# Loading scan and FFN rows inside the preceding sweep, holding w2 behind the last y, and using the first weights piece by piece

## The edit

The first two loads of the scan's rows (`hS_in`) are issued in the last step of the retention sweep. The first two loads of the FFN's rows (`hTC_in`, two transposes by DMA each) are issued inside the last two tiles of the scan, with another wait and the two buffers swapped. The loads of `w2` wait for the last transpose of y. Each piece of the k and v weights has its own semaphore; VectorE scales a piece when it has landed, and the first k and v projections wait piece by piece. `w_out` and the first part of `w_ff1` are loaded three pieces to a group of the scan instead of two. `sums(0)` comes after the fourth unit of its group.

```diff
--- before.py
+++ after.py
...
     hTC = [ca([T, 8, 256], BF16) for _ in range(2)]
+    hTC = [hTC[1], hTC[0]]
     w1hi = ca([T, 6, D_FF], BF16)
...
+            def hS_in(g):
+                if g >= 2:
...
+                else:
+
+                    sp.wait_ge(s("xn"), NT)
+                every_other(sp, "hn_out", g)
+                sp.dma_start(out=hS[g % 2].rearrange("p k t -> p (k t)"), in_=hnT_d[g * T:(g + 1) * T, :]).then_inc(s(f"hS_in{g % 2}"), 16)
...
+                if t == NT - 1:
+
+                    hS_in(0)
+                    hS_in(1)
                 if t - 1 >= NP:
                     y_transpose(t - 1 - NP)
...
-            for k in range(2):
-                sp.wait_ge(s(f"hn_out{k}"), 16 * ((NPAIR - k + 1) // 2))
-            sp.wait_ge(s("xn"), NT)
...
-            hS_in(0)
-            hS_in(1)
             y_transpose(NF - 1)
             yr_out(NF - 1)
...
-                    sp.wait_ge(s("y_own_ps"), 2 * NF)
+                    sp.wait_ge(s("ring_ps"), ringZ(NT - 3 + 2 * p, 1) + 1)
...
                     hS_in(g + 2)
+                if f >= NF - 2 and NF >= 8:
+                    hTC_in(f - NF + 2)
             hb_out(NF - 3)
             xo_in(NF - 1)
             ys_transpose(NF - 1)
             ho_out(NF - 2)
-            hTC_in(0)
             hb_out(NF - 2)
             ho_out(NF - 1)
             hb_out(NF - 1)
-            hTC_in(1)
+            if NF < 8:
+                hTC_in(0)
+                hTC_in(1)
...
             for kc in range(8):
-                wr_part(kc, 1024, "wk_in")
+                wr_part(kc, 1024, f"wk_w2_in{kc}")
...
-                wr_part(kc, 2048, "wv_in")
+                wr_part(kc, 2048, f"wv_w1_in{kc}")
...
-            perm = -(-24 // NPP)
+            perm = -(-20 // (NPP // 2))
...
             y_rstd(NF - 1)
+
+            every_other(pool, "ysT", NF - 1)
             for i in range(8):
-                pool.dma_start(out=w2[:, 4 * i:4 * i + 4, :], in_=w2_d[4 * i * T:(4 * i + 4) * T, :].rearrange("(k p) d -> p k d", p=T)).then_inc(s(f"w2_in{i}"), 16)
+                pool.dma_start(out=w2[:, 4 * i:4 * i + 4, :], in_=w2_d[4 * i * T:(4 * i + 4) * T, :].rearrange("(k p) d -> p k d", p=T)).then_inc(s(f"wk_w2_in{i}"), 16)
...
-                if (t == 0 or t == NP) and i == 0:
+                if t == NP and i == 0:
                     pe.wait_ge(s("wR"), {"k": 8, "v": 16, "q": 24, "g": 32}[name])
...
                 for kc in range(8):
+                    if t == 0 and i == 0:
+
+                        pe.wait_ge(s("wR"), {"k": 0, "v": 8}[name] + kc + 1)
...
-                sums(g2)
+                if g2 >= 1:
+                    sums(g2)
                 conv(g2, 0)
                 unit(g2, 2)
                 conv(g2, 1)
                 unit(g2, 3)
+                if g2 == 0:
+                    sums(0)
                 conv(g2, 2)
...
-                dve.wait_ge(s("wk_in"), 16 * 8)
+                dve.wait_ge(s(f"wk_w2_in{kc}"), 16)
                 rows_by(wR[:, kc, 1024:2048], kc, "wR")
             for kc in range(8):
-                dve.wait_ge(s("wv_in"), 16 * 8)
+                dve.wait_ge(s(f"wv_w1_in{kc}"), 16)
                 rows_by(wR[:, kc, 2048:3072], kc, "wR")
```

More of the change, by code:

```diff
@@ L359, in yr_out @@
                 sp.dma_start(out=yrT_d[f * T:(f + 1) * T, :], in_=yT[f % 2][:]).then_inc(s(f"yr_out{f % 2}"), 16)
+            def hS_in(g):
+                if g >= 2:
+                    if g - 2 == NPP - 1:
+                        sp.wait_ge(s("edge_ps"), 1)
+                    if g - 2 < NPP:
+                        sp.wait_ge(s("ring_ps"), ringU(g - 2, 5) + 1)
+                    else:
+                        sp.wait_ge(s("ring_ps"), ringZ(2 * (g - 2), 1) + 1)
+                    sp.wait_ge(s("dt_ps"), g - 1)
+                else:
+                    sp.wait_ge(s("xn"), NT)
+                every_other(sp, "hn_out", g)
+                sp.dma_start(out=hS[g % 2].rearrange("p k t -> p (k t)"), in_=hnT_d[g * T:(g + 1) * T, :]).then_inc(s(f"hS_in{g % 2}"), 16)
             x_in(0)
@@ L758, in _ @@
             for i in range(6):
-                pool.dma_start(out=w1hi[:, i, :], in_=w1_d[(2 + i) * T:(3 + i) * T, :]).then_inc(s(f"w1hi_in{i}"), 16)
+                pool.dma_start(out=w1hi[:, i, :], in_=w1_d[(2 + i) * T:(3 + i) * T, :]).then_inc(s(f"wv_w1_in{i}"), 16)
             y_rstd(NF - 1)
+            every_other(pool, "ysT", NF - 1)
             for i in range(8):
-                pool.dma_start(out=w2[:, 4 * i:4 * i + 4, :], in_=w2_d[4 * i * T:(4 * i + 4) * T, :].rearrange("(k p) d -> p k d", p=T)).then_inc(s(f"w2_in{i}"), 16)
+                pool.dma_start(out=w2[:, 4 * i:4 * i + 4, :], in_=w2_d[4 * i * T:(4 * i + 4) * T, :].rearrange("(k p) d -> p k d", p=T)).then_inc(s(f"wk_w2_in{i}"), 16)
             ho_root(NF - 2)
@@ L1186, in _ @@
                                 if p == 0 and fc % 4 == 0:
-                                    pe.wait_ge(s(f"w2_in{fc // 4}"), 16)
+                                    pe.wait_ge(s(f"wk_w2_in{fc // 4}"), 32)
                             last = pe.matmul(bank(4 + 2 * j + nb), lhsT=uT[:, fc, j * T:(j + 1) * T], rhs=w2[:, fc, nb * 512:(nb + 1) * 512],
@@ L1728, in _ @@
             for k in range(6):
-                dve.wait_ge(s(f"w1hi_in{k}"), 16)
+                dve.wait_ge(s(f"wv_w1_in{k}"), 32)
                 rows_by(w1hi[:, k, :], 26 + k, "w1hi")
```

## The computation

```python
def reference(x, ...):
    h = concat([zeros(PAD), meta_tokens, x])        # (4, 8256, 1024)
    hn = rmsnorm(h, norm1_w)
    q, k, v, g, z, xbc, dt = split(hn @ w_in)       # 1024 -> 7184 columns
    y_ret = retention(rope(q), rope(k), v, g)       # 8 heads of 128, chunks of 64, recurrent state
    y_ssd = ssd(silu(conv4(xbc)), dt, z)            # 16 heads of 64, state 128, gated group norm
    h = h + concat([y_ret, y_ssd]) @ w_out          # 2048 -> 1024
    u = rmsnorm(h, norm2_w) @ w_ff1                 # 1024 -> 4096
    h = h + square(relu(u)) @ w_ff2                 # 4096 -> 1024
    return rmsnorm(h, final_norm_w)
```

## The kernel as it stood

| | |
|---|---|
| time, median of 3 runs (lowest, highest) | 3154.63 us (2972.19, 3417.96) |
| profiled execution: its time | 2975.15 us |
| profiled execution: span of the slowest core | 2973.5 us |
| TensorE busy | 2784.1 us (94%) |
| VectorE, ScalarE, GpSimd busy | 42%, 42%, 38% |
| the chain that ended last | TensorE 86%, DMA 5%, VectorE 3% |

### Its profile

The page is one execution under the profiler, slowest core; times in us unless marked ns, Lnnn a source line. Parts: engine busy times, 40 slices in busy tenths (PEclk is TensorE's granted clock), DMA queues, the critical chain, the costliest instruction groups (busy, mean ns, idle before and its releaser), DMA issues.

```text
span 2973.5 us, 60904 instructions; the slowest of 8 cores (2956.8 to 2973.5 us)
## 1 busy us (share of the span) xinstructions
PE 2784.1 (94%) x20189; PEld 1832.3 (62%) x20416; DVE 1248.2 (42%) x2081; ACT 1238.9 (42%) x2273; POOL 1133.1 (38%) x1464
## 2 busy tenths in 40 slices
PE   4999999999969899999999999994999999999998
PEld 2444444555557778766677776662766766766765
DVE  4334677667635455544444444452222212212221
ACT  2344333443346666666666666661212212212211
POOL 4877778888823222444443444432000000000000
PEclk9999999999989999999999999997999999999999
DMA  8966666667535543445544554439111111211110
GB/s 154 204 165 160 134 126 136 151 140 148 115 69 99 102 87 72 90 111 122 121 109 113 118 122 113 118 86 297 37 37 51 57 41 49 54 43 48 53 43 22
DMA packets 402719, 306.11 MB, mean 103 GB/s; under 512 B 333168, under 2 KB 341488, under 8 KB 401136
## 3 DMA queue, kind: packets, MB, share of 16 engines
q1 hardware_dynamic: 385104, 251.82, 34.0%
q0 software_dynamic: 17312, 50.37, 9.8%
HBM read 189.44 MB, written 82.31 MB: 91 GB/s over the span
## 4 chain that ended last, share of the span: by engine, by line
PE 86%; DMA 5%; DVE 3%; issue 2%; ACT 2%; SPq 1%; POOL 1%; DVEq 0%; POOLq 0%; ACTq 0%
PE ps L812 20%; PE ps L1174 15%; PE ps L1188 15%; PE ps L900 11%; PE ps L1032 7%; PE ps L923 6%; PE ps L910 4%; DMA arena<-aux 2%; PE ps L969 1%; PE ps L971 1%; PE ps L852 1%; DMA arena<-w_in 1%; DMA arena<-arena 1%; DMA arena<-hb_scr 1%; SPq L476 1%
## 5 line engine op out<-in xcount | busy, mean ns | idle before, releaser
L812 PE MATMUL ps<-arena 128*128 128x512 bf16 x3019 | 688.4, 382 | 45.9 <-DVE arena L1437 23.4
L812 PEld LDWEIGHTS ps<-arena 128*128 128x128 bf16 x3104 | 300.2, 98 | 393.8 <-issue 58.6
L1174 PE MATMUL ps<-arena 128*128 128x256 bf16 x4096 | 452.3, 273 | 13.0 <-DMA arena<-hb_scr 13.0
L1188 PE MATMUL ps<-arena 128*128 128x512 bf16 x2000 | 439.5, 379 | 2.5
L1174 PEld LDWEIGHTS ps<-arena 128*128 128x128 bf16 x4096 | 402.0, 98 | 64.3 <-issue 13.5
L900 PE MATMUL ps<-arena 128*128 128x256 bf16 x3680 | 440.3, 274 | 0.9
L560 POOL TENSOR_SCALAR st<-st 128x1 f32<-128x1 f32 (+2 forms) x193 | 45.7, 237 | 997.6 <-ACT arena L1419 874.2
L900 PEld LDWEIGHTS ps<-arena 128*128 128x128 bf16 x3680 | 358.5, 98 | 52.4
L1427 ACT ACTIVATE arena<-ps 128x512 bf16<-128x512 f32 x256 | 152.8, 597 | 477.3 <-PE ps L1174 475.6
L1188 PEld LDWEIGHTS ps<-arena 128*128 128x128 bf16 x2048 | 200.4, 98 | 238.2
L585 POOL TENSOR_TENSOR arena<-arena 128x512 bf16<-128x512 f32 x194 | 245.7, 1278 | 123.7 <-DVE arena L1466 122.7
(11 more groups left out here) (130 smaller groups left out, 3549.6 us busy)
## 6 DMA issues: line engine op xcount, KB each, us to landing
arena<-xin SPq DMA_DIRECT2D x97, 512.0 KB, 6.0
hnT_scr<-arena SPq DMA_DIRECT2D x33, 512.0 KB, 4.6
arena<-hnT_scr SPq DMA_DIRECT2D x33, 512.0 KB, 3.7
hm_scr<-arena SPq DMA_DIRECT2D x32, 512.0 KB, 4.0
arena<-hm_scr SPq DMA_DIRECT2D x32, 512.0 KB, 5.3
out<-arena SPq DMA_DIRECT2D x32, 512.0 KB, 2.9
w_scr<-w_ff POOLq DMA_DIRECT2D x56, 256.0 KB, 5.5
arena<-w_scr POOLq DMA_DIRECT2D x14, 1024.0 KB, 25.2
```

The costliest lines, as they stand in the source:

```text
L812: last = pe.matmul(bank(n % 3), lhsT=hnT[pair(t) % 2][:, kc, j:j + T], rhs=wR[:, kc, c0:c0 + 512], start=(kc == 0), stop=(kc == 7))
L1174: last = pe.matmul(bank(k % 4)[:, j * 256:(j + 1) * 256], lhsT=w1(kc)[:, c0:c0 + T], rhs=hTC[p % 2][:, kc, :], start=(kc == 0), stop=(kc = ...
L1188: last = pe.matmul(bank(4 + 2 * j + nb), lhsT=uT[:, fc, j * T:(j + 1) * T], rhs=w2[:, fc, nb * 512:(nb + 1) * 512], start=(fc == 0), stop= ...
```

## A guess before measuring

TensorE is busy for 94 per cent of the span, so only three joins can win. Terms: 11 + 10 + 8 + 3 - 2 = 30 us off 2972, so 2942 us, 8 times in 10 between 2922 and 2964.

## Measured

New time over old: 0.9943, so faster.

| | before | changed |
|---|---|---|
| time, median of 7 runs each on one chip | 2975.11 us | 2958.22 us |
| ratio of the times, 95% interval | | 0.9943 [0.9919, 0.9966] |
| span, median of the eight cores in the profiled execution | 2966.2 us | 2950.0 us |
| granted clock of the cores | 0.982 to 0.985 | 0.986 to 0.988 |

The median of 3154.63 us shown further up, like every time above 3000 us here, comes from executions that the chip itself slowed (those with a clock on record show 0.82 to 0.96 on one die or both), so times are compared through the undisturbed ones, and small steps through the medians of the eight cores of the profiled executions.

A forecast was written before the change was run, and what follows sets the result against it.

The forecast's parts named there:

- the start: Start of the kernel: scaling and waiting for the k and v weights piece by piece saves about 3 us.
- three loads a group: Early scan: three weight loads a group instead of two, 1.5 MB, should cost little, 2 us in all.
- The last join: From scan to FFN: 11 us from an earlier last transpose of y, 10 us from FFN rows loaded before w1.
- The wait for the transpose: End of the scan: with w2 held back the last transpose of y lands near 2036 instead of 2047, 11 us.
- The wait behind it: Ahead of the FFN: early rows shrink the 13.0 us wait to about 3 us, 10 us more.
- w2 has the first up-projection to land in: FFN start: w2, held back, has the whole first up-projection to land, so it should not become a new wait.
- The step from retention to the scan: Middle join: the 9.2 us wait for the scan's rows goes and the last attention moves up; net 8 us.
- the term for the moved sums: First scan group: sums behind the fourth unit hold back ScalarE's decay and what follows by perhaps 2 us.
- The rival that the forecast priced at 35 us: Scan: seven groups with heavier loads lose 5 us each, time about 2977 us; no chance of its own given.

## Afterwards

### Why the prediction held, and which of its terms were wrong

The forecast was 2942 us, between 2922 and 2964; the measured 2958.22 us lies inside, 16 us from the middle. It is the width of the range that held it: by the traces three of the four terms came out worse than forecast, by 5, 4 and 9 us, and one, the start, at most 2.5 us better.

**The cause of the gain is the wait that holds w2 back behind the last transpose of y.** Added alone to the kernel before, it brought 2974.91 down to 2955.94 us (0.9939, interval [0.9921, 0.9956]); the whole change measured 0.9943 [0.9919, 0.9966]. Everything else in the change nets to about nothing: the start and the earlier rows of the scan give, three loads a group and the late sums take back.

- *The last join, forecast at 21 us (11 for the transpose, 10 for the FFN's rows).* The way from the transpose's issue to the FFN fell from 48.0 to 31.9 us, 16 us. The wait for the transpose was mis-sized: from issue to the last projection 26.3 became 19.1 us, 7 us and not 11. The forecast let the six pieces of w1 land 15 us after the transpose's issue and the transpose 1 us behind them. The transpose did land 0.7 us behind the last piece, but that piece landed after 18.1 us (medians), hardly different from the 17.7 us with w2 not held: holding w2 back did not hurry w1. The wait behind it went as forecast, from 13.0 to 3.5 us.
- *The credit for those 10 us went to the wrong part.* The forecast gave it to loading the FFN's rows before w1 starts. With the rows loaded late as before and only w2 held back, the wait was 3.55 us all the same and the time 2957.82 us. With the rows early and w2 free the way from the transpose's issue to the FFN was 39.1 us and the time 2967.21 us (0.9981). The hold gives the whole gain; the early rows give half of it, and nothing on top. The landings show why: with the hold as the only change the first pair of rows landed 21.4 us after the issue of y's transpose, during the last output projection, and 47.8 us after it in the kernel before (medians).
- *w2 has the first up-projection to land in.* Right: in the changed kernel no wait for w2 stands among TensorE's waits, though its loads are issued 21 us later (2039.55 instead of 2018.24).
- *The start, forecast at 3 us.* By the last scores of retention the changed kernel is 5.5 us ahead of the kernel before, 4.1 us in the first tile and 5.4 after 14. As argued, TensorE did not wait for the whole set: when the last v piece landed it had done the first k and most of the first v projection, where before it had done the k alone. That the 3 us were mis-sized is not shown: two other profiled executions with the old start (the hold alone, three loads alone) had their last scores 2.1 and 2.3 us sooner than the kernel before, and against them the changed kernel gained 3.2 to 3.4 us.
- *The step from retention to the scan, forecast at 8 us net.* The wait of 9.2 us for the rows went and the last attention moved up, as argued. But the term for the moved sums was 2 us, and it is 5.2: with the sums put back first, the way from the first to the second group is 31.4 instead of 36.6 us and the cores' span 5.2 us shorter. The sums free ScalarE's decay; behind the fourth unit they keep it idle for 8.7 us on core 3.
- *Three loads a group, forecast at 2 us in all.* This is the step that failed most. It said that 1.5 MB in a group should cost little, where a transpose beside 2 MB had stood 9.86 us on the chain. The way from the second to the thirteenth group grew from 208.7 to 219.9 us, 11.2 us; three loads alone in the old kernel made it 220.0. Putting two back in the changed kernel gave 211.8, so some 3 us there stay open. The rival that the forecast priced at 35 us, 5 us in each of seven groups "as the w1 groups do", has the right mechanism and a third of the size; the groups that read 2 MB of w1 lost about 2 us each before the change, not 5.

Why the third load hurts can be read from the groups of the scan, their length by what the kernel reads for weights meanwhile (median of the cores, float32 in HBM):

| weights read in the group | kernel before | three loads alone, on the kernel before |
|---|---|---|
| none | 18.3 us | 18.3 to 18.5 us |
| 1 MB | 18.3 to 19.0 us | |
| 1.5 MB | | 19.3 to 21.0 us |
| 2 MB | 20.1 to 20.3 us | 20.4 us |
| 2.5 MB | | 24.5 us |

Of the 17 us that the seven groups that load with three a group take beyond 18.3 us each, 6.2 fall in the one group of 2.5 MB, in which the last piece of w_out meets two pieces of w1; the ten groups with loads before the change take 6 us beyond it. With three loads the chain goes through the transposes of these groups (seven in the changed kernel, six with three loads alone); in the kernel before it goes through none until the groups of 2 MB. The transfer's own rows agree. Median us from issue to landing between 870 and 1010 us, core 3, ahead the kernel before:

```profile
arena<-arena SPq DMA_TRANSPOSE x16, 5.2
```

and the changed kernel:

```profile
arena<-arena SPq DMA_TRANSPOSE x13, 6.8
```

The Trainium skill, page "DMA: Bandwidth & Descriptors", section "Queues, rings and completion order", says that each DMA engine takes turns between the queues it has work for, a packet at a time. By that rule a transpose shares its engines, turn by turn, with every load in another queue, and the traces agree. From 13 to 14 us after the last transpose of y was issued in the changed kernel (core 3), GpSimd's queue q0 ran as many packets, of 8 KB of w1, as SyncE's q1, of 256 bytes of the transpose, so that each turn moves 32 times as many bytes of w1 (packets, MB, share of the 16 engines):

```profile
q0 software_dynamic: 49, 0.40, 94.6%
q1 hardware_dynamic: 49, 0.01, 5.5%
```

Of the 18.5 us to its landing there, the first 8.5 went to a store and a row load ahead of it in its own queue, which took turns with w1 too. In the early scan a transpose lands in 5.2 us beside two loads a group and in 6.8 us beside three; the last transpose of y was followed by the projection that waits for it 19.1 us after its issue beside w1 and 26.3 us beside w1 and w2.

The terms add up: 5.5 at the start, 4.1 at the step to the scan, -11.2 in the early scan and 16.2 at the last join make 14.6 us, by which the first up-projection starts sooner. Another 1.6 us come in that up-projection, whose granted clock was 1.00 on five of the eight cores and 0.91 to 0.95 on all of them before; the spans differ by 16.2 us. Forecast were 3, 8, -2 and 21. Two loads a group and the sums first were each put back alone (8.1 and 5.2 us shorter spans); both together were not run, and if they add, an estimate is some 2945 us.

### What to carry to other kernels

When a small transfer that an engine waits for runs beside a bulk load that is needed later, hold the bulk load behind it: one wait was worth 16 us by the traces and 19 us by the times, and the load still arrived in time. Spread weight loads over a sweep with a look at its length per group: where a transpose in each group is on the chain, a load more in a group costs, though the loads are all in time and the DMA engines were busy for only 54% of that stretch (870 to 1010 us of the changed kernel). And where two edits attack one wait, try each alone before crediting either.

### What the runs showed that was not expected

- The loss from weights in a group grows faster than the bytes: against 18.3 us it is 0.3 us at 1 MB (middle of eight groups), 1.3 us at 1.5 MB (middle of five), 1.8 to 2.1 us at 2 MB and 6.2 us in the one group of 2.5 MB.
- The first up-projection took 28.11 us in the changed kernel on core 3, at a granted clock of 1.00, and 30.70 us before on core 6, at 0.91, after waits of 3.55 and 13.01 us. The cores of one execution differ: behind the same wait of 3.5 us five of the eight had 1.00 in the changed kernel and two with the hold alone, the others 0.90 to 0.95 and 29.4 to 31.0 us. Behind the waits of 11 to 13.4 us before, none had 1.00. A granted clock of 1.00 is the level of 2.4 GHz throughout, 0.91 a stretch that was partly at 1.2 GHz; what decides between them behind the short wait stays open. The row of core 3 of the changed kernel by windows (us busy, granted clock, DMA share, GB/s):

```profile
2051.90:2080.00 28.10, 28.10 (x257) 1.00 0.94 329
```
